# Streaming encoder layer: Strassen MLP with products four and six exchanged, and the statistics of one column half ahead of the last product

**Trace summary.** How to read it: one execution, slowest core, us unless ns; L and a number is a source line. 1 busy time by engine, 2 the same in 40 slices (tenths; PEclk the granted TensorE clock), 3 DMA queues, 4 the chain that set the end, 5 groups by cost and what they waited for, 6 DMA issues and landing times.

```text
span 1082.1 us, 23922 instructions
## 1 busy us (share of the span) xinstructions
PE 1047.0 (97%) x9485; PEld 982.9 (91%) x9493; DVE 726.1 (67%) x1265; ACT 514.4 (48%) x1024; POOL 619.6 (57%) x559
## 2 busy tenths in 40 slices
PE   8999999999999999999999999999999999999995
PEld 7978999998888888888899999999999999999994
DVE  7973687885666597774244446656645598889886
ACT  6343344543333333333341135877776667765344
POOL 7932466661322256533246666556665487697996
PEclk9999999999999999999999999999999999999998
DMA  7353543320100431222242232343223432523512
GB/s 261 99 89 65 87 97 94 92 72 3 42 4 4 133 99 51 68 78 75 64 146 76 72 88 81 91 181 87 80 90 111 137 102 86 178 79 88 187 58 98
DMA packets 52732, 99.91 MB, mean 92 GB/s; under 512 B 6760, under 2 KB 15344, under 8 KB 52176
## 3 DMA queue, kind: packets, MB, share of 16 engines
q1 hardware_dynamic: 48288, 88.69, 26.6%
q10 hardware_dynamic: 4336, 9.71, 4.5%
HBM read 85.30 MB, written 13.08 MB: 91 GB/s over the span
## 4 chain that ended last, share of the span: by engine, by line
PE 77%; DVE 12%; POOL 4%; issue 3%; ACT 2%; DMA 1%; SPq 0%; POOLq 0%; DVEq 0%; ACTq 0%
PE acc L974 16%; PE acc L1646 15%; PE wk L1646 15%; PE acc L975 11%; PE wk L1134 3%; PE wk L974 2%; POOL p_lo L906 1%; DVE score L2419 1%; PE acc L1184 1%; DVE max L2413 1%; DVE invs L2561 1%; PE wk L975 1%; PE acc L1209 1%; DVE xT L2356 1%; PE wk L1513 1%
## 5 line engine op out<-in xcount | busy, mean ns | idle before, releaser
L826 POOL TENSOR_TENSOR w_hi<-w_raw,ones_w 128x32 fp32r<-128x32 f32 x114 | 40.1, 352 | 236.4 <-PE acc L975 207.1
L829 POOL TENSOR_TENSOR w_lo<-w_raw,w_hi 128x512 fp32r<-128x512 f32 x114 | 162.6, 1427 | 9.5
L906 POOL TENSOR_TENSOR p_lo<-w_raw,p_hi 128x512 fp32r<-128x512 f32 x48 | 80.0, 1669 | 68.8 <-ACT p_hi L2101 67.2
L974 PE MATMUL acc<-h_hi,w_hi 128*128 128x384 f32 x292 | 105.7, 362 | 0.6 <-ACT gt L1995 0.6
L974 PE MATMUL acc<-h_lo,w_hi 128*128 128x384 f32 x292 | 98.7, 338 | 0.0
L974 PE MATMUL acc<-h_hi,w_lo 128*128 128x384 f32 x292 | 98.7, 338 | 0.0
L975 PE MATMUL acc<-h_lo,w_hi 128*128 128x256 f32 x292 | 81.5, 279 | 0.0
L975 PE MATMUL acc<-h_hi,w_lo 128*128 128x256 f32 x292 | 81.5, 279 | 0.0
L975 PE MATMUL acc<-h_hi,w_hi 128*128 128x256 f32 x292 | 81.5, 279 | 0.0
L827 POOL TENSOR_SCALAR w_hi<-w_raw 128x480 fp32r<-128x480 f32 x114 | 80.5, 706 | 0.1
L906 POOL TENSOR_TENSOR w_lo<-w_raw,w_hi 128x512 fp32r<-128x512 f32 x32 | 53.4, 1670 | 40.5 <-ACT w_hi L2101 40.4
(11 more groups left out here) (525 smaller groups left out, 3607.4 us busy)
## 6 DMA issues: line engine op xcount, KB each, us to landing
w_raw<-w SPq DMA_DIRECT2D x226, 256.0 KB, 2.7
a_even<-w SPq DMA_DIRECT2D x16, 256.0 KB, 3.0
line_scratch<-line ACTq DMA_DIRECT2D x8, 384.0 KB
xT<-xT SPq DMA_DIRECT2D x4, 640.0 KB, 6.6
x<-xT ACTq DMA_DIRECT2D x1, 2560.0 KB, 9.1
x_scratch<-x SPq DMA_DIRECT2D x1, 2560.0 KB, 8.6
hid_scratch<-leaving SPq DMA_DIRECT2D x4, 640.0 KB, 4.1
hid_raw<-hid_scratch SPq DMA_DIRECT2D x4, 640.0 KB, 6.9
```

Source lines behind the costliest of these rows:

```text
L826: nc.gpsimd.tensor_tensor(hi[:, s, 0:LEAD], w_raw[:, r, 0:LEAD], ones_w[:], ALU.mult).then_inc(w_high, 1)
L829: nc.gpsimd.tensor_tensor(lo[:, s, :], w_raw[:, r, :], hi[:, s, :].bitcast(F32), ALU.subtract).then_inc(w_split, 1)
L906: nc.gpsimd.tensor_tensor(lo, factor(G, FACTOR[n]), hi.bitcast(F32), ALU.subtract).then_inc(pool_low, 1)
L974: mm(out[:, 0:CUT], w_, x_[:, k0 + b, 0:CUT], start=go, stop=end)
```

**Timings so far.**

- time, median of 3: 1084.29 us (1083.23 to 1084.68)
- profiled execution: own time / span: 1083.84 us / 1082.1 us
- granted TensorE clock, mean: 0.994
- PE busy: 1047.0 us (97%)
- DVE busy: 726.1 us (67%)
- POOL busy: 619.6 us (57%)
- ACT busy: 514.4 us (48%)

**Computes.**

```python
h2 = rms_norm(x, p['norm2_g'])
x = x + jnp.square(jax.nn.relu(h2 @ p['w_ff1'])) @ p['w_ff2']
...
y = rms_norm(x, norm_f_g)     # 640 rows (512 prompt + 128 sample), D_MODEL 1024, D_FF 4096, float32
```

**Change tried.** In all groups the product of S4 and B22 becomes the fourth (n = 3) and that of A12 and B21 the sixth (n = 5). Banks, slots, load order and the waits follow: the fourth product now goes into the bank of the second, and waits for its readout; the load of A12 waits for the low part of the sixth product in place of the fourth. In group 0 three of the four block sums are made one output tile earlier. In the last group the pieces of the second column half (half 1) are then complete after product n = 4; its statistics run ahead of the last product, and its root runs while that product does. Two POOL additions over halves and one over a full tile are replaced by two more statistics matmuls in each half; `form_pair` of the last group moves from n = 2 to n = 1 and the third addition into `y_sum` from (31, 1) to (31, 2).

```diff
-FACTOR = (A11, S1, S2, A12, S3, S4, A22)
-BANK = (0, 1, 0, 2, 0, 1, 0)
-FIRST = (True, True, False, True, False, False, False)
-N_B11, N_T1, N_T2, N_B21, N_T3, N_B22, N_T4 = range(7)
-RAW_SLOT = {A11: 2, A12: 1, A21: 3, A22: 0}
+FACTOR = (A11, S1, S2, S4, S3, A12, A22)
+BANK = (0, 1, 0, 1, 0, 2, 0)
+FIRST = (True, True, False, False, False, True, False)
+N_B11, N_T1, N_T2, N_B22, N_T3, N_B21, N_T4 = range(7)
+RAW_SLOT = {A11: 2, A21: 3, A12: 0, A22: 1}
...
-ADD_Y_AT = {(30, 1): 1, (31, 0): 2, (31, 1): 3}
+ADD_Y_AT = {(30, 1): 1, (31, 0): 2, (31, 2): 3}
...
-            second, half = n in (1, 4, 6), n in (1, 2, 4, 5)
+            second, half = n in (1, 4, 6), n in (1, 2, 3, 4)
...
-                sp.wait_ge(pool_low, pool_count(G - 1, 3))
+                sp.wait_ge(pool_low, pool_count(G - 1, 5))
                 load_block(G, A12)
...
-            add_y(4)
-            add_y(5)
-            add_last(y_seven, 1, 8)
-            add_last(y_six, 0, 7)
+            pool.wait_ge(sq_ready, 2 * KD + 6)
+            pool.wait_ge(sum_set, SUMS + 3)
+            nc.gpsimd.tensor_tensor(y_sq[3][:], y_sq[3][:], y_sq[0][:], ALU.add).then_inc(sum_set, 1)
             scale_y(0, 1)
...
-                if G < ADDS and n in (2, 4, 5):
-                    pe.wait_ge(act_read, 4 * G + {2: 1, 4: 3, 5: 2}[n])
+                if G < ADDS and n in (2, 3, 4):
+                    pe.wait_ge(act_read, 4 * G + {2: 1, 3: 2, 4: 3}[n])
...
-                elif G >= ADDS and n in (2, 4, 5, 6):
-                    pe.wait_ge(out_read, added(G) + {2: 1, 4: 3, 5: 2, 6: 5}[n])
+                elif G >= ADDS and n in (2, 3, 4, 6):
+                    pe.wait_ge(out_read, added(G) + {2: 1, 3: 2, 4: 3, 6: 5}[n])
...
-            pe.wait_ge(out_read, added(END - 2) + 7)
-            last_stat(1, y_six, sq_ready, 2 * KD + 9, first=True)
-            last_stat(1, y_sum, sum_set, SUMS + 6, last=True)
-            last_stat(0, y_sum, sum_set, SUMS + 7, first=True)
-            last_stat(0, y_seven, sq_ready, 2 * KD + 10, last=True)
+            def last_stats(half):
+
+                pe.wait_ge(out_read, added(END - 2) + 7)
+                last_stat(half, y_sum, sum_set, SUMS + 3, first=True)
+                last_stat(half, y_six, sq_ready, 2 * KD + (7 if half else 9))
+                last_stat(half, y_sq[3], sum_set, SUMS + 4)
+                last_stat(half, y_seven, sq_ready, 2 * KD + (8 if half else 10), last=True)
+
+            for G in range(END):
+                for n in range(PRODUCTS):
+                    if G == END - 1 and n == 6:
+                        last_stats(1)
+                    multiply(G, n)
...
+            last_stats(0)
...  (ACT, last group: at n == 5, ahead of the square that the last product needs)
+                            y_weigh(6, TOKENS[1])
+                            last_square(1)
+                            last_half(1)
+                            y_weigh(5, slice(0, T))
+                            last_copy(1)
+                            y_weigh(7, TOKENS[1])
...
-                if pos == KD - 1:
-                    for a in (S1, S3, S2, S4):
-                        block_sum(0, a)
+                for a in {KD - 2: (S1, S3, S2), KD - 1: (S4,)}.get(pos, ()):
+                    block_sum(0, a)
...  (DVE, last group)
+                        if G == END - 1 and n == 6:
+                            last_step(1)
+                            last_root(1)
                         dve.wait_ge(p_used, product(G, n) + 1)
...
-                    if FF2 + 12 < G and n in ((0, 3) if G == FF2 + 13 else (3 if G < END - 1 else 2,)):
+                    if FF2 + 12 < G and n in ((0, 3) if G == FF2 + 13 else (3 if G < END - 1 else 1,)):
...  (DVE, tail)
-            last_step(1)
-            last_root(1)
+            scale_y(2, 1)
             last_step(0)
-            scale_y(2, 1)
             last_root(0)
             scale_y(4, 1)
             scale_y(6, 1)
             scale_y(4, 0)
             scale_y(6, 0)
```

More of the change, by code:

```diff
@@ L134 @@
           (24, 6): (3, N_T1), (25, 0): (3, N_T3), (25, 3): (3, N_T2), (25, 6): (3, N_T4)}
[L135 to L139, removed]
+HIGH_AT = ({(11, 3): (0, N_B11), (12, 3): (0, N_T1), (15, 2): (0, N_T2), (15, 3): (0, N_B22), (15, 4): (0, N_T3),
+            (15, 5): (0, N_B21), (16, 0): (0, N_T4)}
+           | {(17, 4): (1, N_B11), (18, 0): (1, N_T1), (18, 3): (1, N_T2), (18, 5): (1, N_B22), (19, 4): (1, N_T3),
+              (19, 5): (1, N_B21), (19, 6): (1, N_T4)}
+           | {(21, 2): (2, N_B22), (21, 4): (2, N_B21), (22, 1): (2, N_T3), (22, 3): (2, N_T4), (23, 0): (2, N_B11),
               (23, 2): (2, N_T1), (23, 3): (2, N_T2)}
-           | {(24, 2): (3, N_B21), (24, 4): (3, N_B22), (25, 1): (3, N_T1), (25, 2): (3, N_B11), (25, 4): (3, N_T3),
+           | {(24, 2): (3, N_B22), (24, 4): (3, N_B21), (25, 1): (3, N_T1), (25, 2): (3, N_B11), (25, 4): (3, N_T3),
               (26, 0): (3, N_T2), (26, 2): (3, N_T4)})
-REST_AT = {(12, 0): (0, N_B11), (13, 0): (0, N_T1), (15, 3): (0, N_T2), (15, 6): (0, N_B21), (16, 0): (0, N_T3), (16, 1): (0, N_B22),
+REST_AT = {(12, 0): (0, N_B11), (13, 0): (0, N_T1), (15, 3): (0, N_T2), (15, 6): (0, N_B22), (16, 0): (0, N_T3), (16, 1): (0, N_B21),
            (16, 3): (0, N_T4),
-           (18, 0): (1, N_B11), (18, 3): (1, N_T1), (18, 6): (1, N_T2), (19, 0): (1, N_B21), (19, 6): (1, N_T3), (20, 0): (1, N_B22),
+           (18, 0): (1, N_B11), (18, 3): (1, N_T1), (18, 6): (1, N_T2), (19, 0): (1, N_B22), (19, 6): (1, N_T3), (20, 0): (1, N_B21),
            (20, 3): (1, N_T4),
@@ L148 @@
            (26, 0): (3, N_T1), (26, 3): (3, N_B11), (26, 6): (3, N_T3), (27, 0): (3, N_T2), (27, 3): (3, N_T4),
-           (27, 6): (3, N_B22)}
-POOL_REST_AT = {(23, 0): (2, N_B21), (24, 0): (2, N_B22), (27, 0): (3, N_B21)}
+           (27, 6): (3, N_B21)}
+POOL_REST_AT = {(23, 0): (2, N_B22), (24, 0): (2, N_B21), (27, 0): (3, N_B22)}
 SAVED = 12
@@ L523, in build @@
         (l1, l2, u1, u2), (t1, t2, t4) = raw_at[q], sum_at[q]
-        places = (l1, t1, t2, u1, l2, u2, t4)
+        places = (l1, t1, t2, u2, l2, u1, t4)
         hid_raw.append([at(f"hid_raw{q}{n}", kib, [P, 4, HT]) for n, kib in enumerate(places)])
@@ L778, in _ @@
                 if G == 1:
-                    sp.wait_ge(w_split, U_FF - 1)
+                    sp.wait_ge(w_split, U_FF)
                 else:
@@ L920, in scale_out @@
                 nc.gpsimd.tensor_tensor(x, x, both, ALU.mult).then_inc(op_low_p, 1)
[L922 to L933, removed]
             def scale_y(k, half):
@@ L938, in scale_y @@
                 both = root_set[:, TOKENS[half]].rearrange("p (o t) -> p o t", o=1).to_broadcast([P, 2, HT])
-                pool.wait_ge(y_formed, 12 - 2 * half)
+                pool.wait_ge(y_formed, 9 if half else 12)
                 pool.wait_ge(y_weighted, k + 2)
@@ L1616, in bank_wait @@
             def bank_wait(G, n):
-                if G == 0 and n in (0, 3):
+                if G == 0 and n in (0, 5):
                     pe.wait_ge(acc_read, 14 if n == 0 else 16)
@@ L1624, in bank_wait @@
                     pe.wait_ge(out_read, added(G - 2) + 7)
-                if G == 5 and n == 3:
+                if G == 5 and n == 5:
                     pe.wait_ge(rms_read, 3)
-                if G < ADDS and n in (2, 4, 5):
-                    pe.wait_ge(act_read, 4 * G + {2: 1, 4: 3, 5: 2}[n])
+                if G < ADDS and n in (2, 3, 4):
+                    pe.wait_ge(act_read, 4 * G + {2: 1, 3: 2, 4: 3}[n])
                 elif G < ADDS and n == 6:
                     pe.wait_ge(dve_read, 3 * G + 2)
-                elif G >= ADDS and n in (2, 4, 5, 6):
-                    pe.wait_ge(out_read, added(G) + {2: 1, 4: 3, 5: 2, 6: 5}[n])
+                elif G >= ADDS and n in (2, 3, 4, 6):
+                    pe.wait_ge(out_read, added(G) + {2: 1, 3: 2, 4: 3, 6: 5}[n])
             def multiply(G, n):
@@ L1648, in multiply @@
                 done.then_inc(p_used, 1)
[L1650 to L1658, removed]
             def last_stat(half, src, sem_, count, first=False, last=False):
@@ L1665, in last_stat @@
                     done.then_inc(sq_used, 1)
-            pe.wait_ge(out_read, added(END - 2) + 7)
-            last_stat(1, y_six, sq_ready, 2 * KD + 9, first=True)
-            last_stat(1, y_sum, sum_set, SUMS + 6, last=True)
-            last_stat(0, y_sum, sum_set, SUMS + 7, first=True)
-            last_stat(0, y_seven, sq_ready, 2 * KD + 10, last=True)
+            def last_stats(half):
[9 more added lines that the diff above has]
+                    multiply(G, n)
+                if G == 4:
+                    pe.wait_ge(sum_set, 2 * (KD - 1))
+                    pe.wait_ge(dve_read, 3 * G + 3)
+                    for half in range(2):
+                        done = mm(bank(half, 2), mean_d, x_sum2[:, TOKENS[half]], start=True, stop=True)
+                    done.then_inc(sq_used, 1)
+            last_stats(0)
         @block.scalar
```

(71 more changed lines are left out.)

**Effect.** The kernel now needs 0.79% more time.

The changed kernel takes 1092.33 us (1092.28 to 1093.63, 4 runs) against 1083.76 us of the kernel before in the same comparison: ratio 1.0079, with a 95% interval of 1.0067 to 1.0092. It is slower by 8.6 us. The profiled execution has a span of 1091.9 us against 1082.1 us, at a mean granted TensorE clock of 0.995 (0.994 before), so the clock has no part in it.

What follows compares the result with a forecast made beforehand. The prediction took TensorE to bound the MLP. Steady groups at 0 (1.5 us either way) and the tail at +0.7 us summed to +0.7 us: 1085.0 us, range 1082.4 to 1087.4.

Steps and rivals of the forecast that it cites:

- the steady groups: MLP groups before the last: exchanging the products of 32 groups changes the time by 0, with 1.5 us either way.
- the low part comes later: Fourth product in the MLP groups: its low part comes later, a possible cost with no size of its own.
- The fourth product's wait for the second's readout: MLP groups: the fourth product now waits for that readout; in the last group it starts at 1058.15, nearly when the fourth starts.
- The prediction's strongest way to a faster kernel: Early sums remove a 1.2 us wait, last-group readouts come in time: kernel ends at 1082.0 us; chance of faster 0.18.
- The tail: Last group and kernel end: statistics and waits cost, a shorter POOL addition chain returns; in sum +0.7 us.
- the root of half 0: Kernel end: sets the end, starting after statistics end near 1071 to 1071.5, 0.7 us behind the old root's start at 1070.22.
- Half 1's statistics: Last group: four statistics take some 2 us of PE and stand before the last product.
- The group's new waits: Last group: waits for the second product's readout and behind the pair addition, counted at 0.9 us.
- the pair addition: Last group: 1.64 us on DVE, now standing before the third product's readout, which already held the fifth product.
- the stretch behind the root: Kernel end: half 0's scaling stays behind its root in the old order; no gain was counted there.

**Why the prediction was wrong.**

The measured time is 1092.3 us; the prediction said 1085.0 us, within 1082.4 to 1087.4, most likely no difference that counts.

**The step that failed: the steady groups were set at 0, with 1.5 us either way, because PE's waits in the MLP before came to only 3.5 us.** Those waits bound what the exchange could return; they say nothing of what it could cost. It cost 8.6 us before the last group had even started (group 31 starts on PE at 1061.67 us in place of 1053.03). This is the main cause of the measured result, and it is the exchange itself: with the products exchanged, the block sums early and the old end kept, the kernel took 1094.3 us, as slow as with everything. The exchange puts S4's product in a place where raw A12 stood. A12 comes from a load; S4 is A12 minus S2, the last sum of the chain on DVE. The prediction noted that the low part comes later and gave it no price beyond the 1.5 us. Two consequences have one (group times are those of the profiled executions):

- *Group 21, 4.2 us (17.15 us in place of 12.96).* A12's buffer is held until the sixth product's low part is made, so the next load of A12 is issued later, and in this group four 640 KB reloads stand behind it in the same queue. They went out at 922.54 us and no longer at 918.21, ACT stood still for 4.02 us until the data came, and POOL, DVE and PE followed. With the reloads alone put ahead of that load, group 21 took 13.07 us, ACT's wait was gone, and the kernel took 1090.5 us, 1.9 us less. This wait was not looked for; the prediction followed the new order only through the engines.
- *Groups 28 to 30, 3.5 us (13.62, 13.70, 13.15 us in place of 12.31 each).* POOL stood idle 3.30 us in group 28 until S4's high part came (0.49 us before), and in these groups it also scales an output piece in about 3 us, ahead of the fifth product's low part. With that scaling cut to 32 of 640 columns, which leaves most of it out, beside the reloads put first, the three groups took 12.32 us each, the last group lost 1.9 us less ahead of its last product's end, and the kernel took 1084.7 us, level with the kernel before (ratio 1.0005, 0.9996 to 1.0015) and 5.8 us less than with the reloads first alone. In the measured times this is the larger part of the loss. With the scaling only moved behind the fifth product's low part, the sixth's was late, the last group's pair addition waited 3.22 us for the scaling, and the kernel took 1096.8 us, some 2.5 us of it (an estimate) because the clock was granted at half from that wait on: in neither of the two places that were tried did the work fit in the time that was left.

A further 1.5 us went in groups 17 to 19, where PE waited 0.8 us in group 19 for a readout by ACT. ACT waits 1.43 us for S4 in groups 17 and 19 too, ahead of those readouts, but no run took that apart. The fourth product's wait for the second's readout, which the prediction named, cost 0.4 to 0.5 us in groups 22, 26 and 27; in groups 22 to 27 together only 0.7 us were lost, since other waits went. On the other side group 0 gave back 1.4 us, of which group 1 took 0.5 us again. The prediction's strongest way to a faster kernel had put that gain on the early block sums, and the trace bears this out: the 2.78 us for which ACT stood idle until DVE had made S2, and the 1.2 us wait of PE behind it, are gone. No run had the early sums alone.

**The tail, predicted at +0.7 us, came out at +1.1 us** (30.18 us from the start of the last group to the end of the span, 29.04 before), but the agreement is in part luck: the root of half 0 was forecast 0.7 us behind the old one and came 2.6 us behind it, both counted from the last group's start, and 1.4 us that the prediction had at nothing came back behind that root. (Its own figures, 1071 to 1071.5 us against 1070.22, would have made 0.8 to 1.3 us.) Half 1's statistics take 2.2 us ahead of the last product, where some 2 us were counted. The group's new waits were counted at 0.9 us and came to 1.6 us: 1.42 us lost at the fourth product and 0.61 us at the fifth, less the 0.46 us that the fifth lost before. They grew because the scaling on POOL began later in the group, 2.6 us after its start in place of 1.5 us, and an addition on DVE that ran beside it took 3.35 us in place of 2.30 us; with the scaling cut to 32 columns they were all but gone, so the pair addition, to which the prediction ascribed one of them, is not what made it. Behind the last product 2.7 us came back: 1.3 us up to half 0's root, which started 2.9 us behind the last product in place of 4.1, and 1.4 us from that root to the end of the span (10.4 us in place of 11.8). The prediction kept the stretch behind the root as it was; why it became shorter was not taken apart. With the exchange and the old end the same stretch from the last group's start to the end took 30.07 us, so the new end by itself neither gains nor loses.

So the end was near its forecast and was not what counted: 1.1 us of the 9.8 us of span stand there.

**What to carry to other kernels.**

A product that is moved forward needs its operand's whole chain moved forward: ask which of the operands in the new place is the last one of its producer's order, and how idle the engines behind it become while they wait; that PE hardly waits before a change is no sign that it won't after. When a buffer is held longer, read on in the queue that refills it: what stands behind the delayed load, even once in 32 groups, is delayed as well; one such place took 4 us of the profiled execution here. An engine's mean busy share (POOL 57%) hides the few groups where it has an extra 3 us to do; price a delay in those groups.

**What the runs showed of the hardware that was not expected.**

A DVE addition of two tiles of 128x640 numbers took 3.35 us beside POOL's scaling, and 0.98 us a little later, where only 0.3 us of a low part on POOL was left when it began. Each ends 0.68 us behind the end of the POOL instruction beside it (1067.24 and 1071.55 us). And the low part on POOL that began during the short one took 1.88 us, where 1.3 us is the time of most of them. The timelines of DVE and of POOL in the last group of the changed kernel:

```profile
1064.57 3.35 DVE L2869 TENSOR_TENSOR y_sum<-y_sum,y_sq 128x640 f32<-128x640 f32 x1
...
1071.26 0.98 DVE L2869 TENSOR_TENSOR y_sum<-y_sum,y_sq 128x640 f32<-128x640 f32 x1
```

POOL:

```profile
1064.26 2.98 POOL L920 TENSOR_TENSOR ff_out<-ff_out,rstd 128x1280 f32<-128x1280 f32 x1
...
1069.02 2.53 POOL L906 TENSOR_TENSOR p_lo<-w_raw,p_hi 128x512 fp32r<-128x512 f32 x1
1071.52 1.88 POOL L906 TENSOR_TENSOR w_lo<-w_raw,w_hi 128x512 fp32r<-128x512 f32 x1
```

The last group of the kernel before has the same addition beside the scaling (POOL's scaling from 1054.56 us on):

```profile
1055.93 2.30 DVE L2878 TENSOR_TENSOR y_sum<-y_sum,y_sq 128x640 f32<-128x640 f32 x1
```

It began 1.06 us later in the scaling, took 1.05 us less, and also ended 0.68 us behind the scaling. The traces of the seven kernels hold 21 of these additions, 0.97 to 3.40 us long, and each ends 0.68 or 0.69 us behind the end of a POOL instruction. An addition that ran slowly beside POOL's instruction would not keep that distance: it waits for the rest of the instruction. The Trainium skill, "SBUF — State Buffer", section "SBUF: two separate sides", says that the port pair shared by DVE and GpSimd is locked for a whole instruction and the loser blocks fully; the addition's 3.35 us beside the scaling agree with that. So a POOL instruction that starts a microsecond later in a group may cost DVE nearly the whole of its length.
